# Layer 1's attention: denominators folded through DRAM, the bias tables' Exps moved to the first MLP, value projections spread

## The diff under test

The 16 bias tables are now loaded, exponentiated and written to DRAM (`scr_t`) during the first MLP, and the attention loads them ready. Per head, the denominators of all 1,536 queries are one row of `raw`; SyncE stores that row to DRAM, loads it back as 128 partitions x 12 columns, VectorE takes the reciprocal, SyncE stores it and loads it back broadcast over 64 partitions; VectorE multiplies one 64x1536 block per head instead of 64x512 blocks. Only the last head keeps the way over ScalarE. The value projections' tasks go to every second of the eight steps of a pair instead of four steps in a row. The ones in `Vb` are set at the end of GpSimd's part of the MLP, and two waits on `e1` are gone from TensorE's stream.

```diff
-                if c < 6 and 1 <= j <= 4:
-                    out.append(("ve", c // 2 + 1, (c % 2) * 4 + j - 1))
+                if c < 6 and j % 2:
+                    out.append(("ve", c // 2 + 1, (c % 2) * 4 + j // 2))
...
-                if c < 6 and j < 4:
-                    out.append(("va", c // 2 + 1, (c % 2) * 4 + j))
+                if c < 6 and j % 2 == 0:
+                    out.append(("va", c // 2 + 1, (c % 2) * 4 + j // 2))
...
# vector
-                eng.tensor_copy(out=raw1[hh][j], in_=PB[4]).then_inc(ev1.sem, ev1.up(c, hh, j))
-            def normalize1(c, j):
-                ld = LD[(c * 3 + j) % 2]
-                eng.wait_ge(d_rc.sem, d_rc.at(c, j))
-                mul(attn1[0:64, c, blk(j)], raw1[0][j][0:64, :], ld[0:64, :])
-                t = mul(attn1[64:128, c, blk(j)], raw1[1][j][64:128, :], ld[64:128, :])
-                t.then_inc(nr1.sem, nr1.up(c, j))
+                eng.tensor_copy(out=raw1_all[hh][:, blk(j)], in_=PB[4]).then_inc(ev1.sem, ev1.up(c, hh, j))
+            def reciprocals1(c, hh):
+                eng.wait_ge(dn_ld.sem, dn_ld.at("a1", c, hh))
+                eng.reciprocal(out=dsm1, in_=dsm1).then_inc(rc1.sem, rc1.up(c, hh))
+            def normalize1(c, hh):
+                ps = slice(64 * hh, 64 * hh + 64)
+                eng.wait_ge(dn_ld.sem, dn_ld.at("d1", c, hh))
+                mul(attn1[ps, c, :], raw1_all[hh][ps, :], LD[ps, :]).then_inc(nr1.sem, nr1.up(c, hh))
...
-                if g % 22 in (17, 20):
-                    normalize1(c, 0 if g % 22 == 17 else 1)
-                if g % 22 == 5 and c:
-                    normalize1(c - 1, 2)
+                if c and g % 22 == 5:
+                    reciprocals1(c - 1, 1)
+                if c and g % 22 == 10:
+                    normalize1(c - 1, 1)
+                if g % 22 == 16:
+                    reciprocals1(c, 0)
+                if g % 22 == 21:
+                    normalize1(c, 0)
+                if c == 7 and g % 22 in (17, 20):
+                    normalize_last(0 if g % 22 == 17 else 1)
...
# scalar
+            def table(h):                                  # called in the first MLP, 3 to a group of 12 or 16 Relus
+                eng.wait_ge(t_in[h % 2].sem, t_in[h % 2].at("s", h))
+                act(Tst[h % 2], Tst[h % 2], AF.Exp).then_inc(t_exp.sem, t_exp.up(h))
...
-            def table(h):
-                eng.wait_ge(t_in[h % 2].sem, t_in[h % 2].at(h))
-                act(T1[h % 2], T1[h % 2], AF.Exp).then_inc(t_exp.sem, t_exp.up(h))
-            def den(c, j):
...
-                act(ld[0:64, :], raw1[0][j][64:128, :], AF.Ln)
-                act(ld[64:128, :], raw1[1][j][0:64, :], AF.Ln).then_inc(d_ln.sem, d_ln.up(c, j))
...
-                act(ld, ld, AF.Exp, scale=-1.0).then_inc(d_rc.sem, d_rc.up(c, j))
...
# sync
+            for h in range(16):
+                eng.wait_ge(t_exp.sem, t_exp.at(h))
+                eng.dma_start(out=scr_t[h], in_=Tst[h % 2]).then_inc(ts_out.sem, ts_out.up(h))
+                eng.wait_ge(ts_out.sem, ts_out.at(h))
+                if h + 2 < 16:
+                    stage(h + 2)
...
+            def den1(c, hh, step):
+                ...
+                if step == 0:
+                    eng.wait_ge(ev1.sem, ev1.at(c, hh, 2))
+                    eng.dma_start(out=flat[0], in_=raw1_all[hh][o:o + 1, :])...
+                if step == 1:
+                    eng.wait_ge(dn_st.sem, dn_st.at("a1", c, hh))
+                    eng.dma_start(out=dsm1, in_=fold[0])...
+                if step == 4:
+                    eng.wait_ge(rc1.sem, rc1.at(c, hh))
+                    eng.dma_start(out=fold[1], in_=dsm1)...
+                if step == 5:
+                    ...
+                    src = scr_d[1][hh, 0:1536].unsqueeze(0).to_broadcast([64, 1536])
+                    eng.dma_start(out=LD[ps, :], in_=src)...
             for g in range(176):
+                den1(g // 22, 0, g % 22 - 13)
+                if g >= 22:
+                    den1(g // 22 - 1, 1, g % 22 - 2)
                 if g == 154:
                     eng.wait_ge(s1.sem, s1.at(153))
                     ...
                     for qi in range(3):
                         eng.dma_start(out=xT1[:, :, blk(qi)], in_=scr_x[:, :, blk(qi)])...
```

More of the change, by code:

```diff
@@ L235, in emit @@
     scr_x = nc.dram_tensor("scr_x", [128, 8, 1536], F32, kind="Internal").ap()
+    scr_d = [nc.dram_tensor("scr_d%d" % i, [2, NTOK], F32, kind="Internal").ap() for i in range(2)]
+    scr_t = [nc.dram_tensor("scr_t%d" % h, [128, 1024], F32, kind="Internal").ap() for h in range(16)]
     row_k = [s.rearrange("(h t) k -> h (t k)", h=8) for s in scr_k]
@@ L351, in emit @@
         top[0] = N0
-        raw1 = [[put("raw%d_%d" % (i, j), 512) for j in range(3)] for i in range(2)]
-        LD = [put("rden%d" % i, 512) for i in range(2)]
+        raw1_all = [put("raw%d" % i, 1536) for i in range(2)]
+        LD = put("rden", 1536)
         assert top[0] <= N1
@@ L356, in emit @@
         Vb = [put("Vb%d" % i, 16 * 384, BF16).rearrange("p (t a d) -> p t a d", t=16, a=2) for i in range(2)]
+        top[0] = N1
+        Tst = [put("Tst%d" % i, 1024) for i in range(2)]
+        dsm1 = nc.alloc_sbuf_tensor_at("dsm1", [128, 12], F32, offset=N1 + 24576)[:, :]
         top[0] = X0
@@ L393, in emit @@
         st_mm, st_sq, st_rd, r_mm, r_add = sig("st_mm"), sig("st_sq"), sig("st_rd"), sig("r_mm"), sig("r_add")
-        c_ln, c_rs, c_tr, c_cp, c_st = sig("c_ln"), sig("c_rs"), sig("c_tr"), sig("c_cp"), sig("c_st", 16)
+        c_rs, c_tr, c_cp, c_st = sig("c_rs"), sig("c_tr"), sig("c_cp"), sig("c_st", 16)
         u_mm, u_eva, u_evd, pd_mm, pd_ev, mx_mm, mx_ev = (sig("u_mm"), sig("u_eva"), sig("u_evd"), sig("pd_mm"), sig("pd_ev"),
@@ L404, in emit @@
         m1, relu, asq, m2, m2_ev = sig("m1"), sig("relu"), sig("asq"), sig("m2"), sig("m2_ev")
+        dn_st, dn_ld, rc1 = sig("dn_st", 16), sig("dn_ld", 16), sig("rc1")
         l_set, pen_in, x_sp = sig("l_set"), sig("pen_in", 16), sig("x_sp", 16)
@@ L409, in emit @@
                               [sig("t_in%d" % i, 16) for i in range(2)])
+        ts_out = sig("ts_out", 16)
         t_exp, s1, e1, pl1, pv1 = sig("t_exp"), sig("s1"), sig("e1"), sig("pl1"), sig("pv1")
-        ev1, d_ln, d_rc, nr1, l_o, l_oe = sig("ev1"), sig("d_ln"), sig("d_rc"), sig("nr1"), sig("l_o"), sig("l_oe")
+        ev1, d_rc, nr1, l_o, l_oe = sig("ev1"), sig("d_rc"), sig("nr1"), sig("l_o"), sig("l_oe")
         y_st = sig("y_st", 16)
@@ L1292, in scores1 @@
                         eng.wait_ge(l_ev.sem, l_ev.at(c, "k", 3))
-                if g >= 2:
-                    eng.wait_ge(e1.sem, e1.at(g - 2))
                 out = psum[:, (g % 2) * 1024:(g % 2) * 1024 + 1024]
@@ L1329, in values1 @@
                 if kind == "p":
-                    eng.wait_ge(e1.sem, e1.at(g))
                     for s in range(2):
@@ L1392, in out_part @@
                     t.then_inc(l_o.sem, l_o.up(qi, m))
-            eng.wait_ge(nr1.sem, nr1.at(6, 2))
+            eng.wait_ge(nr1.sem, nr1.at(6, 1))
             for m in (0, 1, 2, 3, 5, 6, 4):
@@ L1399, in tensor @@
             eng.wait_ge(nr1.sem, nr1.at(7, 0))
+            eng.wait_ge(nr1.sem, nr1.at(7, 1, 0))
             for m in range(7):
@@ L1403, in tensor @@
             for qi in range(1, 3):
-                eng.wait_ge(nr1.sem, nr1.at(7, qi))
+                eng.wait_ge(nr1.sem, nr1.at(7, 1, qi))
                 for m in range(8):
@@ L1803, in v_evac1 @@
                 if v < 2:
-                    if (grp, v) != (0, 0):
+                    if (grp, v) == (0, 0):
+                        eng.wait_ge(l_set.sem, l_set.at("v"))
+                    else:
                         eng.wait_ge(l_vst.sem, l_vst.at(*((grp, 0) if v else (grp - 1, 1))))
@@ L1821, in tabled @@
                 if i == 2:
-                    eng.wait_ge(t_exp.sem, t_exp.at(h))
+                    eng.wait_ge(t_in[h % 2].sem, t_in[h % 2].at(h))
                 t3 = T1[hh].rearrange("p (r q) -> p r q", r=16)
@@ L1833, in evacuate1, with normalize_last @@
                 if c:
-                    eng.wait_ge(nr1.sem, nr1.at(c - 1, j))
-                eng.tensor_copy(out=raw1[hh][j], in_=PB[4]).then_inc(ev1.sem, ev1.up(c, hh, j))
-            def normalize1(c, j):
-                ld = LD[(c * 3 + j) % 2]
-                eng.wait_ge(d_rc.sem, d_rc.at(c, j))
-                mul(attn1[0:64, c, blk(j)], raw1[0][j][0:64, :], ld[0:64, :])
-                t = mul(attn1[64:128, c, blk(j)], raw1[1][j][64:128, :], ld[64:128, :])
-                t.then_inc(nr1.sem, nr1.up(c, j))
+                    eng.wait_ge(nr1.sem, nr1.at(c - 1, hh))
+                eng.tensor_copy(out=raw1_all[hh][:, blk(j)], in_=PB[4]).then_inc(ev1.sem, ev1.up(c, hh, j))
[6 more added lines that the diff above has]
+                mul(attn1[ps, c, :], raw1_all[hh][ps, :], LD[ps, :]).then_inc(nr1.sem, nr1.up(c, hh))
+            def normalize_last(j):
+                ps = slice(64, 128)
```

(75 more changed lines are left out.)

## The program it belongs to

```python
def neighbourhood_attention(q, k, v, k_ctx, v_ctx, rel_bias):   # layer 1, 16 heads of 64
    ...
    bias = jnp.where(col_mask[None, None], bias, NEG_INF)...     # per head, learned: a "bias table"
    s_loc = jnp.einsum('bqhd,bikhd->bhqik', qr, kb) * scale + bias[None]
    s_ctx = jnp.einsum('bqhd,blhd->bhql', qr, k_ctx) * scale
    p = jax.nn.softmax(jnp.concatenate([s_loc, s_ctx], axis=-1), axis=-1)
    return einsum(p_loc, vb) + einsum(p_ctx, v_ctx)

for i in range(2):       # layer 0: pooling + latent attention; layer 1: neighbourhood attention
    x = x + g1 * mixer_i(modulate(x, ...))
    x = x + g2 * (jnp.square(jax.nn.relu(modulate(x, ...) @ w1)) @ w2)
```

## Where the time went without the edit

| what | value |
|---|---|
| median of 3 runs | 2104.4 us (2102.58 to 2306.44) |
| profiled execution, its own time / span | 2103.95 us / 2102.2 us |
| busy over the span | PE 89%, DVE 61%, ACT 51%, POOL 17% |
| 1250 to 1300 us (end of the first MLP, first norm of layer 1) | PE 33.60 of 50 us, clock 0.78 |
| 1450 to 1500 us (in the attention) | PE 46.10, ACT 41.30, DVE 37.62 of 50 us, clock 0.97 |
| 1600 to 1650 us | PE 42.07, ACT 42.42, DVE 38.09 of 50 us |
| 1670 to 1680 us (last pair, `x` being reloaded) | PE 7.74 of 10 us, clock 0.64, DMA engines full, 218 GB/s |
| 1680 to 1690 / 1690 to 1700 us | DMA 296 / 298 GB/s |
| ACT in the first MLP (page, slices from 890 to 1210 us) | about 1 tenth busy |
| one pair of heads, from the chain of waits (1450.39 to 1544.22 us is two pairs) | 46.9 us, so 2.1 us a unit |

### Profiler output for the unedited kernel

The page is one execution under the profiler, slowest core; times in us unless marked ns, Lnnn a source line. Parts: engine busy times, 40 slices in busy tenths (PEclk is TensorE's granted clock), DMA queues, the critical chain, the costliest instruction groups (busy, mean ns, idle before and its releaser), DMA issues.

```text
span 2102.2 us, 31507 instructions; the slowest of 8 cores (2092.0 to 2102.2 us)
## 1 busy us (share of the span) xinstructions
PE 1881.0 (89%) x9574; PEld 864.7 (41%) x9748; DVE 1276.8 (61%) x1859; ACT 1078.3 (51%) x1457; POOL 359.9 (17%) x341
## 2 busy tenths in 40 slices
PE   1898869889899999999999996898888899999998
PEld 0343423344444444444444443444444334444443
DVE  0455544656566447466666686577777646566657
ACT  2454558778888966311111125587888836211120
POOL 2312254414334213000000024000001002000000
PEclk9999979999999999999999997999999879999999
DMA  9841041255757693322222235131224332322323
GB/s 185 148 82 26 17 99 53 61 89 88 110 72 131 92 214 48 45 41 41 41 41 41 41 91 121 36 61 41 54 48 76 79 107 46 55 41 41 57 45 120
DMA packets 108320, 153.59 MB, mean 73 GB/s; under 512 B 14208, under 2 KB 70464, under 8 KB 106624
## 3 DMA queue, kind: packets, MB, share of 16 engines
q0 software_dynamic: 72224, 82.38, 27.2%
q1 hardware_dynamic: 35936, 69.19, 11.2%
HBM read 216.58 MB, written 17.33 MB: 111 GB/s over the span
## 4 chain that ended last, share of the span: by engine, by line
PE 71%; DVE 9%; ACT 7%; issue 6%; DMA 3%; another core or an unknown queue 1%; POOL 1%; DVEq 0%; ACTq 0%; POOLq 0%; SPq 0%
PE psum L695 71%; DMA x_b<-xall 2%; DVE w L1617 2%; DVE x L1413 2%; ACT PT L1887 1%; ACT h_mlp L1888 1%; ACT E L1887 1%; DVE PL L1416 1%; DVE tmp_m L1413 1%; DVE KT L1413 1%; DVE KTL L1413 1%; DMA RA<-scr_k 1%; POOL sq L2258 1%; ACT sstat L1887 0%
## 5 line engine op out<-in xcount | busy, mean ns | idle before, releaser
L695 PE MATMUL psum<-h_mlp,w 128*128 128x512 bf16 (+1 forms) x2193 | 501.2, 381 | 15.4 <-ACT relu L1887 8.5
L1887 ACT ACTIVATE PT<-psum 128x1024 bf16<-128x1024 f32 (+1 forms) x440 | 416.0, 987 | 70.6 <-PE psum L695 60.1
L1887 ACT ACTIVATE relu<-psum 128x512 f32<-128x512 f32 (+1 forms) x224 | 131.5, 589 | 516.0 <-PE psum L695 504.2
L695 PE MATMUL psum<-act,w 128*128 128x512 bf16 (+1 forms) x1759 | 381.4, 376 | 10.1 <-DVE xT L1413 8.4
L695 PEld LDWEIGHTS psum<-h_mlp,w 128*128 128x128 bf16 x2240 | 219.8, 99 | 268.6 <-issue 28.1
L1416 DVE TENSOR_TENSOR act<-relu 128x512 bf16<-128x512 f32 (+1 forms) x224 | 152.2, 683 | 223.7 <-ACT relu L1887 223.7
L695 PE MATMUL psum<-QT,KT 96*128 96x512 bf16 (+2 forms) x896 | 256.7, 369 | 10.2 <-POOL QT L2258 4.1
L695 PEld LDWEIGHTS psum<-act,w 128*128 128x128 bf16 x1792 | 175.6, 98 | 214.0 <-issue 11.4
L695 PE MATMUL psum<-PT,Vh 128*128 128x512 bf16 (+2 forms) x853 | 247.9, 369 | 3.0 <-ACT PT L1887 0.6
L1413 DVE SCALAR_TENSOR_TENSOR xT<-psum,mods,xT 128x512 f32<-128x512 f32 (+1 forms) x288 | 207.3, 732 | 32.5 <-PE psum L695 10.2
L1413 DVE SCALAR_TENSOR_TENSOR x<-psum,mods,x 128x512 f32<-128x512 f32 x216 | 159.4, 749 | 34.9 <-PE psum L695 15.7
(11 more groups left out here) (180 smaller groups left out, 2073.5 us busy)
## 6 DMA issues: line engine op xcount, KB each, us to landing
w<-w_mlp POOLq DMA_DIRECT2D x32, 1024.0 KB, 13.0
w<-w_ada POOLq DMA_DIRECT2D x24, 1024.0 KB, 12.4
x_b<-xall POOLq DMA_DIRECT2D x9, 1024.0 KB, 19.2
T<-rbt SPq DMA_DIRECT2D x16, 512.0 KB, 3.7
RA<-scr_k SPq DMA_DIRECT2D x40, 192.0 KB, 3.9
xT<-xall SPq DMA_DIRECT2D x3, 2048.0 KB, 23.9
x<-scr_x SPq DMA_DIRECT2D x3, 2048.0 KB, 28.1
RB<-scr_k SPq DMA_DIRECT2D x40, 128.0 KB, 4.0
```

The source lines that it names most:

```text
L695: return eng.matmul(out, lhsT=lhsT, rhs=rhs, start=start, stop=stop)
L1887: return eng.activation(out=out, in_=in_, func=func, scale=scale)
```

## A guess before measuring

In layer 1's attention TensorE was taken as busiest, with ScalarE also near its limit. From 2104.4 us, minus 16 (waits regained) plus 21 (last-pair stall) gave 2109.4, about 2110 us; range 2080 to 2132 us.

## Measured

The edit cost 1.0% of the run time.

The change made the kernel 1% slower: 2127.35 us (median of 10 runs) against 2104.54 us, ratio 1.0103, 95% interval 1.0086 to 1.0119. The profiled execution's slowest core had a span of 2122.8 us, against 2102.2 us before. Times of kernels are medians over all executions, while the ratios leave out those, some per cent longer, in which cores of a die ran at a lower clock.

A forecast was written before the change was run, and what follows sets the result against it.

The forecast's parts named there:

- the sign: Whole kernel: slightly slower, about 2110 us from 2104.4; chances 4% faster by over 2%, 91% within 2%, 5% slower by over 2%.
- That step of the prediction: Last pair: pair 6's second head's denominators wait behind three reloads of x, stalling VectorE's reciprocal, then TensorE; 21 us lost.
- five units of slack: Last pair: five units, 11 us, subtracted from 28.1 + 3.7 us before VectorE stands at the reciprocal of unit 159.
- the gain in the steady part: Layer 1's attention: about half of TensorE's 32.9 us behind exponentials and table products comes back, 16 us.
- three groups of reciprocal work: Layer 1's attention: the reciprocals' three groups and the table Exps leave ScalarE; 30.1, 15.1 and 17.0 us busy time listed.
- The part about the steady hops: Steady attention: two dependent hops per head, 7.4 us, are hidden by four to five units of 2.1 us.
- The first MLP stayed as it was: First MLP: it should stay as it is; no size given.

The follow-up runs named there:

- e1: Not a run: a name in the kernel's code that TensorE's stream waits on; the whole change removes three of these waits.

## Looking back

### Why the prediction was right in the sign and short in the size

The kernel became 1% slower, 2127.4 against 2104.5 us. **The main cause is the order of transfers in SyncE's queue.** The change lets the denominators of each head go through DRAM over SyncE, and in the last pair the three 2 MB reloads of `x` are issued ahead of those of pair 6's second head. On the slowest core, issuing the reloads held SyncE for 21.8 us and the 6 KB row behind them needed 10.3 us more to land; VectorE, which works in program order, stood 28.7 us at the reciprocal, and TensorE 24.4 us behind it. With the reloads moved behind the last of these transfers, and nothing else changed, the kernel took 2102.9 us, 24 us less, and the last pair up to the output projection 81.5 us instead of 103.1.

**That step of the prediction was right in its mechanism.** It foresaw that this head's row would be queued behind the reloads, that VectorE would stand at that reciprocal and TensorE after it, and put it at 21 us, out of the reload's 28.1 us to landing, one hop of 3.7 us and five units of slack. Measured were 21.6 us in that stretch. That the two numbers meet is in part luck. In the prediction's own terms, on the slowest core, the row had landed 32.2 us after the first reload was issued (not 28.1), the hop behind it took 4.6 us (not 3.7), and VectorE arrived 8.1 us after the reload's issue (not 11): a wait of 28.7 us. The stretch grew by only 21.6 because with the reloads out of the way VectorE still waited there, 6.8 us. And the larger part of the delay was not the row's time in the queue: over the eight cores the row was issued 18.0 us late, because SyncE was still issuing the reloads, and then took 8 us longer to land than with the late reload. The Trainium skill, "DMA: Bandwidth & Descriptors", section "Queues, rings and completion order", says that on each DMA engine the descriptors of a ring are consumed in ring order. The trace fits that and cannot show more, as it does not tell the rings apart: the 6 KB row, issued at 1686.5 us behind 6 MB, had landed at 1696.9 us, 1 us after the second reload and 4 us ahead of the third.

**The step that failed is the gain in the steady part, put at 16 us.** The prediction said that with ScalarE relieved *and the value projections spread* about half of TensorE's 32.9 us of waits for exponentials and table products would come back. From pair 1 to pair 7 the eight cores took 283.5 us before and 285.5 us after: nothing came back. Relieving ScalarE alone did bring an amount like the forecast one: with the projections left in four steps in a row (and the reloads late) this stretch took 266.5 us, 17 us less than before. Of these, the tables' Exps alone brought 5 us (278.5), the fold of the denominators 12 (with three waits on `e1` that went with it). But spreading the projections took it back: the same kernel with them spread took 286.3 us, 19.8 us more, and 2102.9 us instead of 2084.9 in all. The prediction had counted the spread as a help, without a row for it.

The 17 us are not quite the mechanism of the forecast either, which was half of the waits for ScalarE and for table products. Nearly all of those went, and new waits for keys came. TensorE's waits in the steady part of one core (core 2), before:

```profile
PE psum L695 <- ACT E L1887: 18.0, 22, 1.5
PE psum L695 <- DVE PL L1416: 8.3, 7, 1.7
```

With ScalarE relieved and the projections in a row, these two were 1.4 and 1.8 us, and 11.6 us of waits for VectorE's keys had come up: 15.0 us of waits in all instead of 28.2. The rest of the gain is TensorE's own work, 251.0 us instead of 254.8, at a clock of 0.99 instead of 0.98. (The prediction also speaks of three groups of reciprocal work; its rows show two, 30.1 and 15.1 us, and the 17.0 us are the tables.)

Why it costs shows in what TensorE waits for. With ScalarE relieved and the projections spread, the exponentials were gone from that list and 27.6 us stood at VectorE's evacuations: 12.1 us keys, 6.8 us `raw`, 5.6 us queries, 3.1 us table products. With the projections in a row 15.0 us were left, and the waits for `raw` and for queries were gone altogether; in the timeline a 1.91 us projection stands where TensorE otherwise waits 0.48 us for `raw` and 0.95 us for the queries. Another 7 us of the difference on that core is TensorE's own work at a clock of 0.99 instead of 0.96; that the spread lowered the clock is not shown. While ScalarE still made the reciprocals, the same spread hardly changed the time (278.5 us in a row, 279.2 spread), because it traded one wait for another: the waits for exponentials fell from 13.4 to 2.3 us and those for table products from 7.7 to 3.0, and 17 us of waits for keys, queries and `raw` came up. With the reciprocals off ScalarE there was nothing left to trade. That the spread costs, how much, and only with the fold, is shown by runs; that it does so because the projections no longer cover those evacuations is read from the timeline, and no run moved one projection alone.

**The part about the steady hops was nearly right.** The four transfers per head were said to be hidden by four to five units. Of 15 reciprocals on the slowest core 11 did not wait, the three short waits add to 7.7 us, the longest 5.6 us, where the row's store took 6.6 us until the load behind it could be issued and that load 6.0 us to land, against 1.3 and 1.5 us in the quickest heads. With the late reload the critical one still waited 6.8 us.

**The first MLP stayed as it was**, as said: TensorE was busy 374.50 and 374.61 of 380 us there, though ScalarE had 16 Exps more.

In sum: -17 (ScalarE relieved, steady) +20 (spread) +22 (reload ahead) -4 (the last pair itself, 85.6 to 81.5) makes +21 us, and the cores' spans show +21 (2096.9 to 2117.8 on average; differences under 1.5 us in the other stretches nearly cancel). Forecast were -16 for the first two together and +21 for the last two.

### What to carry to other kernels

When a chain of small dependent transfers is put on a queue, list everything large that is issued on the same queue ahead of each link, in the program's order, and count the time in which the issuing engine itself is held as well as the time to landing; the steady state says nothing about the one place where 6 MB stand in front. And when a change relieves one engine, don't count on a rearrangement that suited the old limit: here the same spread of TensorE's work was neutral while ScalarE limited and cost 20 us once ScalarE's waits, which it had been trading away, were gone. Time the parts of such a change apart, since a gain of 17 us and a loss of 20 us looked like nothing at all.

### What the runs showed that was not expected

- Issuing is not always short: three 2 MB DMA instructions held SyncE's sequencer 21.8 us when issued at 1664.6 us (the longest 18.5 us), and 6.8 us when issued at 1696.1 us in the kernel with the late reload. In the kernel before, the same three held it 20.7 us on core 0 and 12.6 us on core 6, which did no harm, since nothing stood behind them. A 6 KB store usually costs it 0.24 us.
- The granted clock fell to 0.50, the 1.2 GHz level, in the ten microseconds ahead of the stall and was still there from 1700 to 1720 us, after TensorE had stood still for 24 us; two matmuls of 512 columns then took 1.01 to 1.03 us instead of 0.60. From 1660 to 1670 us, before it fell, TensorE had been busy 8.35 of 10 us. This need not be the stall's doing: before the change, without a stall, the same core was at 0.50 from 1670 to 1700 us, with TensorE busy 27.1 of 30 us.
- A reciprocal of 128x12 on VectorE took 0.22 us, and one 64x1536 product 1.75 us where three of 64x512 took 2.06 us (3 x 0.685).
